# A hybrid decoder step on one core: four edits to waits, order and tile size

## The diff under test

1. PE's wait for the constants moves from the head of its list to `norm_sums(0)`, the first product that reads them.
2. `bonus_sums(c - 1)` moves from before to behind the first piece of row r, for c = 1 to 3.
3. Among the gate rows: on ACT the waits for the stores and the load of `sst` move from before piece 12 to behind the copies of the sample's small products (before piece 15). On PE the sample's result is turned behind piece 34 and no longer behind piece 32; mean and variance move by three and two pieces. On ACT the copies that belong to them move by two pieces.
4. In the second level of the inverse only the quarter that is not zero is multiplied and copied: PE uses 64 rows and 64 columns with 64 moving columns. DVE copies 64 partitions of 4 x 64 elements, where it multiplied by the mask or added over 128 partitions of 4 x 128.

```diff
+        upper, lower = slice(0, HD), slice(HD, P)
...
-            act.wait_ge(sem("p_stored"), 16 * 16)
-            act.wait_ge(sem("g2_stored"), 16 * 8)
-            act.wait_ge(sem("p_dve"), prep(P_DVE, "d3", 3))
-            act.dma_start(sst[:].rearrange("p i j -> p (i j)"), ins["wkvs"]).then_inc(sem("u_loaded"), 16)
             gates(12, 15)
             act.wait_ge(sem("pe_sample"), step("mm_ulora_g", 0))
...
             nc.scalar.activation(s4[:, 6], bank[4][:, 0:4 * NS].rearrange("p (c t) -> p c t", c=4), ACT.Copy)\
                 .then_inc(sem("u_act"), 1)
+            act.wait_ge(sem("p_stored"), 16 * 16)
+            act.wait_ge(sem("g2_stored"), 16 * 8)
+            act.wait_ge(sem("p_dve"), prep(P_DVE, "d3", 3))
+            act.dma_start(sst[:].rearrange("p i j -> p (i j)"), ins["wkvs"]).then_inc(sem("u_loaded"), 16)
             gates(15, 17)
...
-            gates(22, 35)
+            gates(22, 37)
             act.wait_ge(sem("pe_sample"), step("mm_uy", 0))
...
-            gates(35, 40)
+            gates(37, 42)
             act.wait_ge(sem("u_dve"), U_DVE.index("u_centred") + 1)
...
-            gates(40, 48)
+            gates(42, 48)
...
                     dve.wait_ge(sem(f"mm_x{g}"), 2 * i + lv + 1)
+                    if lv:
+                        nc.vector.tensor_copy(xx[lower, hs, upper], bank[(4, 7)[g]][lower].rearrange("p (h t) -> p h t", h=4)[:, :, upper])\
+                            .then_inc(sem(f"x_ready{g}"), 1)
+                        continue
...
                     dve.wait_ge(sem(f"mm_tt{g}"), 2 * i + lv + 1)
-                    TT_(tt[:, hs], (tt if lv else tb[1])[:, hs], bank[2 + g][:].rearrange("p (h t) -> p h t", h=4), ALU.add)\
+                    if lv:
+                        nc.vector.tensor_copy(tt[upper, hs, lower], bank[2 + g][upper].rearrange("p (h t) -> p h t", h=4)[:, :, lower])\
+                            .then_inc(sem(f"tt_ready{g}"), 1)
+                        continue
+                    TT_(tt[:, hs], tb[1][:, hs], bank[2 + g][:].rearrange("p (h t) -> p h t", h=4), ALU.add)\
                         .then_inc(sem(f"tt_ready{g}"), 1)
...
         def _(pe):
-            pe.wait_ge(sem("cst_loaded"), 16)
...
                 if n == 0:
+                    pe.wait_ge(sem("cst_loaded"), 16)
                     pe.wait_ge(sem("n_added"), KD)
...
                 rw_piece(k, 2)
+                rw_piece(r, 0)
                 if c:
                     bonus_sums(c - 1)
-                rw_piece(r, 0)
                 decay_lora(c)
...
                     for h in range(4):
-                        last = pe.matmul(bank[(4, 7)[g]][:, h * P:(h + 1) * P], nq[0][:, 4 * g + h], t[:, 4 * g + h],
-                                         start=True, stop=True)
+                        if lv:
+                            last = pe.matmul(bank[(4, 7)[g]][lower, h * P:h * P + HD], nq[0][upper, 4 * g + h, lower],
+                                             t[upper, 4 * g + h, upper], start=True, stop=True)
...
                     for h in range(4):
-                        last = pe.matmul(bank[2 + g][:, h * P:(h + 1) * P], xx[:, 4 * g + h], t[:, 4 * g + h],
-                                         start=True, stop=True)
+                        if lv:
+                            last = pe.matmul(bank[2 + g][upper, h * P + HD:(h + 1) * P], xx[lower, 4 * g + h, upper],
+                                             t[lower, 4 * g + h, lower], start=True, stop=True)
...
-            gate_pieces(23, 33)
+            gate_pieces(23, 35)
             pe.wait_ge(sem("u_ygathered"), 32)
...
-            gate_pieces(33, 35)
+            gate_pieces(35, 38)
             pe.wait_ge(sem("u_act"), U_ACT.index("u_y") + 1)
...
-            gate_pieces(35, 38)
+            gate_pieces(38, 40)
             pe.wait_ge(sem("u_dve"), U_DVE.index("u_centred") + 1)
...
-            gate_pieces(38, 48)
+            gate_pieces(40, 48)
```

More of the change, by code:

```diff
@@ L2271, in crossed @@
                     for h in range(4):
-                        last = pe.matmul(bank[(4, 7)[g]][:, h * P:(h + 1) * P], nq[0][:, 4 * g + h], t[:, 4 * g + h],
-                                         start=True, stop=True)
+                        if lv:
+                            last = pe.matmul(bank[(4, 7)[g]][lower, h * P:h * P + HD], nq[0][upper, 4 * g + h, lower],
+                                             t[upper, 4 * g + h, upper], start=True, stop=True)
+                        else:
+                            last = pe.matmul(bank[(4, 7)[g]][:, h * P:(h + 1) * P], nq[0][:, 4 * g + h], t[:, 4 * g + h],
+                                             start=True, stop=True)
                     last.then_inc(sem(f"mm_x{g}"), 1)
@@ L2288, in joined @@
                     for h in range(4):
-                        last = pe.matmul(bank[2 + g][:, h * P:(h + 1) * P], xx[:, 4 * g + h], t[:, 4 * g + h],
-                                         start=True, stop=True)
+                        if lv:
+                            last = pe.matmul(bank[2 + g][upper, h * P + HD:(h + 1) * P], xx[lower, 4 * g + h, upper],
+                                             t[lower, 4 * g + h, lower], start=True, stop=True)
+                        else:
+                            last = pe.matmul(bank[2 + g][:, h * P:(h + 1) * P], xx[:, 4 * g + h], t[:, 4 * g + h],
+                                             start=True, stop=True)
                     last.then_inc(sem(f"mm_tt{g}"), 1)
```

## The computation

```
xn = RMSNorm(x);  P = xn @ W_in          (q, k, v, rwkv columns, two merge gates)
A  = dilated window attention on q, k, v (3 groups x 4 heads x 64)
B  = RWKV-7 time mixing (8 heads x 64; delta rule, matrix state per head)
x  = x + (sigmoid(g_a) * A + sigmoid(g_b) * B) @ W_o
x  = x + W_down(silu(gate) * val),  gate, val = conv3(RMSNorm(x) @ W_up)
```

## Baseline

| What | Value |
|---|---|
| Median of 3 runs | 1989.64 us (1986.84 to 1991.64) |
| The profiled execution: own time | 1981.49 us |
| The profiled execution: span, first to last instruction | 1979.7 us |
| Mean granted TensorE clock | 0.987 of full speed |
| PE busy | 1882.8 us (95%) |
| DVE busy | 1057.7 us (53%) |
| POOL busy | 509.4 us (26%) |
| ACT busy | 478.0 us (24%) |

### Profiler output for the unedited kernel

One profiled execution on the slowest core, in us unless ns is written; L12 is line 12 of the kernel. 1 busy time (PEld: TensorE's weight loads), 2 busy tenths in 40 slices (PEclk: granted clock), 3 DMA queues, 4 the chain that ended last, 5 costly groups with the idle time before them and its releaser, 6 DMA issues.

```text
span 1979.7 us, 31433 instructions
## 1 busy us (share of the span) xinstructions
PE 1882.8 (95%) x12463; PEld 1802.6 (91%) x12463; DVE 1057.7 (53%) x1285; ACT 478.0 (24%) x829; POOL 509.4 (26%) x318
## 2 busy tenths in 40 slices
PE   5999999999988989999998799999999999999998
PEld 5999998778888988888888799999999999999998
DVE  5978316766387846656668856444554544500000
ACT  4221324344121123343341122222122221100000
POOL 3222222221224410010102133323223233333332
PEclk9999999999999999999999899999999999999999
DMA  4222222433565573363345334333323322383231
GB/s 170 86 78 82 86 65 55 150 132 136 183 192 161 173 240 91 93 160 79 97 152 167 104 129 150 116 118 107 128 107 117 109 88 78 107 328 113 75 97 47
DMA packets 171936, 244.73 MB, mean 124 GB/s; under 512 B 60064, under 2 KB 128848, under 8 KB 170832
## 3 DMA queue, kind: packets, MB, share of 16 engines
q1 hardware_dynamic: 124040, 150.38, 24.5%
q10 hardware_dynamic: 47800, 92.99, 13.7%
HBM read 173.26 MB, written 88.87 MB: 132 GB/s over the span
## 4 chain that ended last, share of the span: by engine, by line
PE 79%; DVE 12%; issue 4%; DMA 3%; ACT 2%; SPq 0%; ACTq 0%; DVEq 0%
PE bank L1995 47%; PE bank L2526 13%; PE bank L2078 4%; PE bank L2240 3%; PE bank L2100 2%; PE bank L2257 2%; DVE gq L1583 1%; PE bank L2272 1%; PE bank L2015 1%; PE bank L2289 1%; DMA srow<-svec 1%; PE bank L2337 1%; PE bank L2211 1%; DVE nsum L1323 1%; DVE sqr L1454 1%
## 5 line engine op out<-in xcount | busy, mean ns | idle before, releaser
L1995 PE MATMUL bank<-ahi,whi 128*128 128x344 f32 x1776 | 579.4, 326 | 5.5 <-ACT stage L1002 3.8
L1995 PE MATMUL bank<-ahi,wlo 128*128 128x344 f32 x1776 | 569.4, 321 | 0.0
L1995 PE MATMUL bank<-alo,whi 128*128 128x344 f32 x1776 | 569.0, 320 | 0.0
L702 POOL TENSOR_SCALAR whi<-wraw 128x1024 fp32r<-128x1024 f32 x130 | 155.8, 1199 | 1157.6 <-PE bank L1995 830.1
L1995 PEld LDWEIGHTS bank<-ahi,whi 128*128 128x128 f32 x1776 | 336.0, 189 | 17.2 <-issue 9.9
L1995 PEld LDWEIGHTS bank<-alo,whi 128*128 128x128 f32 x1776 | 335.9, 189 | 3.1 <-issue 3.0
L1995 PEld LDWEIGHTS bank<-ahi,wlo 128*128 128x128 f32 x1776 | 335.6, 189 | 0.0
L704 POOL TENSOR_TENSOR wlo<-wraw,whi 128x1024 fp32r<-128x1024 f32 x130 | 320.2, 2463 | 10.8
L1920 DVE TENSOR_TENSOR ug<-bank,nrs 128x344 f32<-128x344 f32 x132 | 68.0, 516 | 230.2 <-PE bank L1995 229.9
L2526 PE MATMUL bank<-hhi,whi 128*128 128x344 f32 x528 | 168.2, 320 | 1.7 <-DVE yst L1977 1.1
L2526 PE MATMUL bank<-hhi,wlo 128*128 128x344 f32 x528 | 168.0, 319 | 0.0
(11 more groups left out here) (330 smaller groups left out, 3172.9 us busy)
## 6 DMA issues: line engine op xcount, KB each, us to landing
wraw<-in_wst SPq DMA_DIRECT2D x136, 512.0 KB, 3.5
hloT<-hlo_st ACTq DMA_DIRECT2D x22, 516.0 KB, 2.7
hlo<-hloT ACTq DMA_DIRECT2D x22, 516.0 KB, 9.9
gT<-stage ACTq DMA_DIRECT2D x16, 516.0 KB, 3.0
nq<-nqs SPq DMA_DIRECT2D x16, 512.0 KB, 3.4
nq<-nq SPq DMA_DIRECT2D x16, 512.0 KB, 4.7
gring<-gT ACTq DMA_DIRECT2D x13, 516.0 KB, 3.7
out_qkT<-stage ACTq DMA_DIRECT2D x12, 516.0 KB, 3.0
```

The source lines that it names most:

```text
L702: nc.gpsimd.tensor_scalar(whi[:, s], wraw[:, s], 1.0, 0.0, ALU.mult, ALU.add).then_inc(sem("w_hi"), 1)
L1995: last = pe.matmul(out[:, 0:PC], wpart[a][:, s, k], by[b][:, k, n * PC:(n + 1) * PC], start=(k == 0 and (a, b) == (0, 0)), stop=(k == KD - ...
```

## On the chip

Change in run time: -1.5%.

| | Kernel before | Changed kernel |
|---|---|---|
| Median of 4 runs each, beside one another | 1988.24 us (1984.45 to 1991.64) | 1954.65 us (1952.75 to 1956.99) |
| Profiled execution, own time | 1981.49 us | 1956.03 us |
| Span | 1979.7 us | 1954.2 us |
| Mean granted clock | 0.987 | 0.985 |
| PE busy | 1882.8 us (95%) | 1879.6 us (96%) |

The ratio of the runs is 0.9847, with a 95% interval of 0.9824 to 0.987: 30.4 us faster (25.8 to 35.0). The two profiled executions differ by 25.5 us only.

What follows compares the result with a forecast made beforehand. PE was taken to bound the kernel, losing time only at waits and the slower clock behind them. 3.8 - 10.4 - 2.4 - 7.1 - 10.9 = -27.0 us from the median 1989.64 gave 1962.6, range 1951 to 1975.

Steps and rivals of the forecast that it cites:

- part 3: Sample's steps among the gate rows: -2.4 us up to the transposes and -7.1 us behind them.
- part 4: Inverse's second level cut to its quarter: `tt` 1.36 us earlier a tile, -10.9 us in eight (-6.5 to -19.5).
- Part 1: Start, constants' wait moved: PE waits longer for `nsum`, delayed by POOL's split meeting DVE's adds; +3.8 us (-0.7 to +4.5).
- The -0.7: At the start: the favourable bound, -0.7 us, if POOL's split of the third block misses DVE's adds.
- Part 2: Bonus sums behind a piece: two chunks each save a 3.3 us wait and 1.84 of slow clock; -10.4 us (bound -6.6).
- The eviction: Before gate piece 12: without ACT's wait PE saves 3.8 and 2.0 us; vectors late at the transposes, -2.4 (0 to -4.2).
- The turning: Sample's result turned later: 8.5 us saved at `sym`, DVE's list late by 1.4, so -7.1 us (-3.1 to -8.5).
- they give nothing: Rival: the gate rows' waits only move, to the vectors, DVE's list and the loads; 17.5 us faster, 1972.1; chance 0.12.
- The quarter in the time of the whole: Rival, inverse's second level: the quarter takes PE as long, or `tt` stays as late; 16.1 us faster, 1973.5; chance 0.12.
- the clock holds at the vectors: Rival: the start costs nothing and the clock holds at the 3.2 us wait; 32.6 us faster, 1957.0; chance 0.18.
- Weight loads that are not hidden: Rival, inverse's second level: each of 256 records costs its 136 ns weight load on top; 18.7 us slower, 2008.3; chance 0.03.
- The other rule weighed: Tiles: a tiling-mode change drains TensorE; 32 shape changes at 136 ns take 4.4 us, leaving -6.5; not counted.

Runs made afterwards that it cites:

- part1_alone: Kernel before with only PE's wait for the constants moved to `norm_sums(0)`: 1988.60 us beside 1986.51, ratio 1.0018.
- part2_alone: Kernel before with only the bonus sums moved behind the first piece of row r: 1976.16 us beside 1986.51, ratio 0.9946.
- small_weights_split: Changed kernel with the 24 small-weight multiplications in two groups, 8 ahead of gate piece 13 and 16 behind it: 1961.27 us beside 1984.53 for the kernel before.
- all_three: Changed kernel with the last bonus sums a piece later, first piece 3 ahead of the norm sums, POOL's split held behind the adds: 1945.87 us, 0.9799 of before.
- changed_again: The changed kernel run once more, unaltered, beside the kernel before: 1960.02 us against 1985.55, ratio 0.9868.
- part4_alone: Kernel before with only the inverse's second level cut to its quarter: 1976.15 us beside 1986.51, ratio 0.9956.

## Review

### Why the prediction was right

1962.6 us was forecast from a median of 1989.64, 27.0 us faster. The runs beside one another gave 30.4 (25.8 to 35.0), and a second time 26.2 (21.4 to 31.0). Both hold the forecast of 27.0; the median itself, 1954.65, lies 8.0 below 1962.6. The total is nearer than its terms, and that part is luck: part 3 gave 3.8 us more than its term and part 4 gave 2.2 less. Point by point:

**Part 1, right, and its mechanism shown.** Forecast +3.8, measured +3.6 (0.4 to 6.8). The split of the third block meets the adds and delays `nsum` by 2 us, in five profiles of six. PE's wait becomes 5.9 us in part1_alone, inside the 5.8 to 7.8 worked out. What follows on the clock was sized at 1.8. In part1_alone the norm sums take 2.63 us and piece 3 behind them 4.85; in the chain of before they took 1.42 and 3.78. That is 2.3. The first head sums come 4.5 us later than in the profile of before, and 3.1 of that are left at the sample's small weights. The split's long instruction missed the adds once, in the very profile that came with the result, so that from it alone the step would have looked wrong. The -0.7 put down for that case did not come even there: PE's wait of 3.6 us was followed by the lower clock, and the first head sums were 1.9 us late. The Trainium skill, SBUF — State Buffer, section Who interferes with whom, says that VectorE and GpSimd share a pair of ports under an exclusive lock, and that a VectorE instruction with two inputs in SBUF contends with a GpSimd one that reads SBUF. The rows agree: the add that met L706 at 31.29 ended at 34.50, 1.1 us behind the end of L706 (30.19 and 3.20, 33.39), about what an undisturbed add lasts.

**Part 2, right.** -10.4 forecast, -10.7 (-14.7 to -6.8) measured, and 5.1 for the one that was left, at its own wait. In the profile of part2_alone the way from the first `decay_lora` to the bonus sums of chunk 3 is 188.37 us and not 198.86, 10.5 less. A piece longer than the wait removes it and the fall of the clock behind it, both.

**Part 3, sign and mechanism right, size short by 4.** Two steps failed.
- *The eviction.* "PE loses neither the 3.8 us nor the slow piece, 2.0 us" is half wrong. The wait went, the piece stayed slow, 5.42 for 5.78. It was put down to the wait, but behind the 24 short multiplications it is slow without one, in six profiles of seven. So PE came to the transposes 4.1 us earlier and not 5.8. The vectors were ready 4.1 us earlier, nearly the 4.2 worked out. The wait stayed at 1.6, where 3.2 and a fall of the clock were charged. The part gave 4.1 and not 2.4. Where the piece kept its clock (small_weights_split and all_three), PE waits 3.8 and 4.7 and the transposes take 5.28, so the clock did fall behind them. But 2.2 and 2.1 us of these waits are POOL's split beside the vectors, which the sum did not have. Without it they would be about 1.6 and 2.6 (an estimate from the 3.28 us that the vectors take in the changed kernel), and not 3.2. Whether the clock would fall behind those is not shown.
- *The turning.* The 8.5 us for the wait and the slow pair were right, and a wait of 0.6 before the mean (L2415) went too. Of that 1.4 were taken off, since DVE's list would be late. It was late, nearly: DVE's idle time before the first `xx` is 0.38 us now, 8.88 before. But PE waits at the first scores for `vg`, 4.6 us, and DVE has cleared `qz` by 689.3 and POOL has filled it by 691.2, 1.3 us before them. The load follows the last gate piece and hides the list. The row of 11.77 us for `vg` stood in the prediction; it was not set against the list.

**Part 4, right, a fifth too large.** -10.9 forecast, -8.7 (-12.1 to -5.4) measured. The timeline of PE in tile 1, changed kernel:

```profile
775.11 1.14 PE L2283 MATMUL bank<-ti,nq 64*64 64x64 f32 x16
776.18 2.00 PE L2267 MATMUL bank<-vg,pt 128*128 128x64 f32 x16
778.02 0.61 PE L2204 MATMUL bank<-cst,kt 128*128 128x128 f32 x4
...
781.54 1.14 PE L2304 MATMUL bank<-tt,xx 64*64 64x64 f32 x16
782.61 1.13 PE L2221 MATMUL bank<-ar,kt 64*128 64x256 f32 x8
...
784.13 1.09 PE L2340 MATMUL bank<-tt,atm 128*64 128x128 f32 x16 [0.38 <-DVE tt L1609]
```

From start to start the sets take 1.07 us, as estimated. The whole ones took 1.78 and 1.88 so counted, not 1.95 (797.83 to the next set at 799.61, and 804.77 to 806.65). So PE saves 1.52 and not 1.72: the 1.95 of the sum is the length of a set whose end overlaps the next. Three of the four neighbours of the two sets last about 0.1 longer than before (from start to start 0.53 for 0.44, 1.84 for 1.73 and 0.52 for 0.43), 0.3 in a tile. The wait for `tt` is 0.38 for 0.21. An undisturbed tile is 41.49 us before and 40.36 now, 1.13 and not 1.36, 9.0 for eight.

**The rivals.** The gate rows gave 13.3 us, so that they give nothing is out. The quarter in the time of the whole is out by 1.07. The start did cost; the other half of that rival, that the clock holds at the vectors, came true, since the wait there stayed at 1.6. Its 32.6 us lie inside the first interval (25.8 to 35.0), so it is the parts that rule it out and not the total. Weight loads that are not hidden: 16 loads of 135 ns, 2.2 us, lie in sets of 1.07, all in the same 64 rows. The rule of the Trainium skill, TensorE: Matmul & The Clock Gate, Part 3, The mechanism, that a load overlaps only where the row group differs, does not hold for these rows. The other rule weighed, TensorEngine Tiling (Array Packing), section Tiling Modes, would have cost 4.4 us by the price taken there. The rows show about half of that: 0.3 us a tile at the neighbours, 2.2 in eight. Whether a drain is the cause is not shown.

### What to carry to other kernels

A piece of independent work put in front of a wait paid twice here, for the wait and for the clock behind it; but what the engine wins is kept only up to the next wait, so look up which wait that is, and what the load or the list behind it does, before you subtract anything. An engine that starts earlier makes others start earlier: a split on GpSimd moved onto VectorE's adds, and in two kernels onto the sample's vectors too; at the adds one line held it back. One profile shows one outcome of such a collision, so read several before you call a step wrong.

### What was not expected of the hardware

**The clock fell without a wait.** Behind 24 multiplications of 8 columns in 2.45 us, with PE busy throughout, the granted clock of the next piece was 0.69, and it was 0.68 to 0.69 in six profiles of seven. In the seventh, all_three, it was 1.00 with the same work. Behind 16 of them it was 1.00 in the one execution that has them. Why is open.

**The clock falls in the tiles, in some executions of either kernel.** Windows of the changed kernel, of part1_alone (with the whole product) and of changed_again:

```profile
910.00:915.00 5.00, 4.70 (x32) 4.59 (x30) 3.35 (x4) 0.60 (x1) 0.00 (x0) 0.73 0.00 0
915.00:920.00 5.00, 5.00 (x25) 5.00 (x25) 0.00 (x0) 0.43 (x1) 0.00 (x0) 0.50 0.01 3
```

```profile
770.00:780.00 10.00, 9.35 (x60) 8.65 (x57) 5.57 (x6) 1.36 (x3) 0.00 (x0) 0.74 0.01 2
780.00:790.00 10.00, 10.00 (x78) 9.59 (x79) 4.01 (x6) 2.20 (x8) 0.79 (x2) 0.75 0.04 14
```

```profile
830.00:840.00 10.00, 9.01 (x69) 8.07 (x69) 6.96 (x9) 3.61 (x11) 0.00 (x0) 0.85 1.04 287
840.00:850.00 10.00, 10.00 (x65) 9.71 (x65) 3.36 (x5) 2.25 (x9) 1.28 (x2) 0.64 0.05 16
```

From 910 to 915 PE is busy for 4.70 of 5 us and no wait ahead is over 0.4 us, yet the clock goes down to 0.50, its lower level. From one L2286 of a new tile to the next, the tile with it lasts 43.9 us (883.34 to 927.25), and the same tile without it 39.87 (893.20 to 933.07 in changed_again). Behind the waits at the first scores the clock is low in every profile. From 780 us on it does not fall in the profiles of before, part4_alone and all_three. In the others it falls at one or more of a few places. It is 219 to 221 us behind the first scores in three profiles with the quarter and 289 in two; with the whole product it is 57 in three and 265 in three. So the place is the same again and again, and whether it falls there is not. It is most of the spread of the tiles' times above. What sets it off was not found, and no run here tried to.
